# Head norms without array packing, earlier state loads and a reordered ScalarE queue in a hybrid decoder step

**Profile.** The page is one execution under the profiler, slowest core; times in us unless marked ns, Lnnn a source line. Parts: engine busy times, 40 slices in busy tenths (PEclk is TensorE's granted clock), DMA queues, the critical chain, the costliest instruction groups (busy, mean ns, idle before and its releaser), DMA issues.

```text
span 1069.9 us, 21578 instructions
## 1 busy us (share of the span) xinstructions
PE 1042.4 (97%) x8482; PEld 1024.5 (96%) x8482; DVE 679.2 (63%) x875; ACT 513.1 (48%) x689; POOL 88.7 (8%) x152
## 2 busy tenths in 40 slices
PE   8999999999999998999999999999999999999998
PEld 7999999989898987999999999999999989999997
DVE  5666654478968556866665467666545986666543
ACT  6444443465683544644444364444434464444434
POOL 5800000010001110200000020000001020000001
PEclk9899999999999999999999999999999999999999
DMA  7565655789794422566655558566555436665551
GB/s 221 160 203 177 187 167 189 134 206 185 154 140 156 116 73 67 168 203 181 178 177 178 178 159 250 178 176 177 178 182 171 138 111 200 182 179 177 178 176 41
DMA packets 135062, 177.92 MB, mean 166 GB/s; under 512 B 5806, under 2 KB 120574, under 8 KB 134992
## 3 DMA queue, kind: packets, MB, share of 16 engines
q1 hardware_dynamic: 131600, 165.74, 54.8%
q0 software_dynamic: 3328, 11.38, 3.6%
q10 hardware_dynamic: 80, 0.05, 0.0%
HBM read 171.19 MB, written 6.52 MB: 166 GB/s over the span
## 4 chain that ended last, share of the span: by engine, by line
PE 87%; DVE 7%; ACT 3%; issue 1%; DMA 1%; ACTq 0%; DVEq 0%
PE ps L1547 26%; PE ps L1548 26%; PE ps L1549 26%; PE ps L1373 1%; DVE w_lo L1062 1%; PE ps L1380 1%; ACT w_hi L518 1%; DVE C L648 1%; DMA raw<-in_w_in_even 1%; DVE xw_lo L1083 1%; PE ps L1362 1%; DVE rstd L1089 1%; PE ps L1392 1%; PE ps L1535 0%; DVE x L1071 0%
## 5 line engine op out<-in xcount | busy, mean ns | idle before, releaser
L1062 DVE TENSOR_TENSOR w_lo<-raw,w_hi 128x1024 fp32r<-128x1024 f32 x311 | 381.6, 1229 | 298.5 <-ACT w_hi L518 297.7
L518 ACT CAST w_hi<-raw 128x1024 fp32r<-128x1024 f32 x311 | 324.5, 1049 | 440.7 <-PE ps L1549 417.3
L1547 PE MATMUL ps<-xw_hi,w_hi 128*128 128x264 f32 x1472 | 422.8, 287 | 7.0 <-ACT sg L548 4.6
L1548 PE MATMUL ps<-xw_lo,w_hi 128*128 128x264 f32 x1472 | 421.7, 286 | 0.0
L1549 PE MATMUL ps<-xw_hi,w_lo 128*128 128x264 f32 x1472 | 420.9, 286 | 0.0
L1547 PEld LDWEIGHTS ps<-xw_hi,w_hi 128*128 128x128 f32 x1472 | 279.7, 190 | 10.4 <-issue 7.7
L1549 PEld LDWEIGHTS ps<-xw_hi,w_lo 128*128 128x128 f32 x1472 | 278.9, 189 | 0.0
L1548 PEld LDWEIGHTS ps<-xw_lo,w_hi 128*128 128x128 f32 x1472 | 278.6, 189 | 0.1
L1549 PE MATMUL ps<-a_hi,w_lo 128*128 (+1 forms) x704 | 200.6, 285 | 0.0
L1547 PE MATMUL ps<-a_hi,w_hi 128*128 (+1 forms) x704 | 200.4, 285 | 0.0
L1548 PE MATMUL ps<-a_lo,w_hi 128*128 (+1 forms) x704 | 200.3, 285 | 0.0
(11 more groups left out here) (350 smaller groups left out, 792.9 us busy)
## 6 DMA issues: line engine op xcount, KB each, us to landing
raw<-in_ffn_w_gate SPq DMA_DIRECT2D x88, 512.0 KB, 3.8
raw<-in_ffn_w_up SPq DMA_DIRECT2D x88, 512.0 KB, 3.8
raw<-in_ffn_w_down SPq DMA_DIRECT2D x88, 512.0 KB, 3.4
raw<-in_w_in_even SPq DMA_DIRECT2D x32, 512.0 KB, 7.7
raw<-in_w_out_even SPq DMA_DIRECT2D x8, 512.0 KB, 4.2
raw<-in_pool_w_in SPq DMA_DIRECT2D x8, 512.0 KB, 3.5
out<-SBUFS POOLq DMA_DIRECT2D x4, 512.0 KB, 3.8
PT<-in_x_prompt SPq DMA_DIRECT2D x2, 512.0 KB, 4.3
```

The source lines that it names most:

```text
L518: nc.scalar.copy(w_hi[:, w % SPL, :], raw[:, w % RAW, :]).then_inc(hi_done, 1)
L1062: nc.vector.tensor_tensor(w_lo[:, w % SPL, :], raw[:, w % RAW, :], w_hi[:, w % SPL, :].bitcast(F32), ALU.subtract).then_inc(lo_done, 1)
L1547: mm(out, wh, hi, start=first, stop=False)
L1548: mm(out, wh, lo, start=False, stop=False)
```

**Starting point.**

- median of 3 runs: 1072.97 us (1071.66 to 1074.91)
- the profiled execution: 1071.66 us, its span 1069.9 us
- mean granted TensorE clock: 0.995
- TensorE busy: 1042.4 us (97% of the span), 8482 matmul records
- VectorE busy: 679.2 us (63%)
- ScalarE busy: 513.1 us (48%)
- GpSimd busy: 88.7 us (8%)
- DMA: 177.92 MB, 166 GB/s over the span
- chain that ended last: TensorE 87%, VectorE 7%, ScalarE 3%, DMA 1%

**Computes.**

```python
def l2norm(t):
    return t * lax.rsqrt(jnp.sum(t * t, axis=-1, keepdims=True) + EPS)

def even_mixer(h, s_hg, s_gdn, conv_buf, ...):
    p = h @ w_in                                   # 1024 -> 4104
    ...
    o_a, s_hg_new = hgrn2_recurrence(q_a, k_a, ia, logg, s_hg)       # 4 heads of 128
    o_a = rmsnorm(o_a, hg_norm_w) * jax.nn.sigmoid(oga)
    conv = jax.nn.silu(short_conv(concat([conv_buf, qkv])))          # 4 taps
    qb, kb, vb = jnp.split(conv, 3, axis=-1)
    qb = l2norm(heads(qb)) * GDN_HEAD_DIM ** -0.5
    kb = l2norm(heads(kb))
    g = -jnp.exp(a_log) * jax.nn.softplus(a + dt_bias)
    beta = jax.nn.sigmoid(bb)
    o_b, s_gdn_new = gated_delta_recurrence(qb, kb, vb, g, beta, s_gdn)   # 4 heads of 128
    o_b = rmsnorm(o_b, gdn_norm_w) * jax.nn.silu(z)
    y = concat([o_a, o_b]) @ w_out
```

**Modification.** The sums of squares for the norms, which put the result of a head on a strip of 32 partitions with four matmuls side by side in the array, now put eight (or four) rows on partitions 0 to 7 by matmuls that accumulate into one region. The factors are spread by matmuls over all 128 rows instead of 32-row strips; `RN` and `RN2` are set to zero once for that. ScalarE's Silu of the value channels moves ahead of the gate exponentials, and the roundings of slots 9 and 10 move behind the gate's Ln. GpSimd issues the state loads without waiting for the projection's slots.

```diff
-        part_sel = sb("part_sel", [P, 48])
-        qscale = sb("qscale", [P, 1])
+        esel = sb("esel", [P, 8, 8])
+        emean = sb("emean", [P, 8, 8])
+        qscale = sb("qscale", [8, 1])
...
             tap0(4)
-            slots(6, 7)
+
             act.wait_ge(st("gate_rows"), 1)
             A.activation(GB[:, 6, :], GB[:, 7, :], ACT.Sigmoid).then_inc(st("gate_act"), 1)
             link(A.activation(GB[:, 1, :], GB[:, 0, :], ACT.Abs))
             link(A.activation(GB[:, 3, :], GB[:, 1, :], ACT.Exp, scale=-1.0))
-            slots(7, 8)
             A.activation(ab8[:, 2:3], ab8[:, 1:2], ACT.Exp)
             A.activation(GB[:, 4, :], GB[:, 3, :], ACT.Ln, bias=1.0).then_inc(st("gate_act"), 1)
-            slots(8, 10)
+            slots(6, 10)
...
             A.copy(SMALL[:, 0:32], ps[:, 6, 0:32]).then_inc(st("gb_tok"), 1)
+            act.wait_ge(st("conv"), 2)
+            A.activation(C[:, 8:12, :], C[:, 8:12, :], ACT.Silu).then_inc(st("conv_silu"), 1)

             act.wait_ge(st("gb_rows_mm"), 1)
             A.activation(SMALL[:, 96:128], ps[:, 7, 0:32], ACT.Exp)
...
-            A.activation(RN[:, :], ps[:, 7, 0:TOK], ACT.Sqrt, bias=eps[:, 0:1]).then_inc(st("norm_root"), 1)
+            A.activation(RN[0:8, :], ps[0:8, 7, 0:TOK], ACT.Sqrt, bias=eps[0:8, 0:1]).then_inc(st("norm_root"), 1)
             slots(18, 22)
-            act.wait_ge(st("conv"), 2)
-            A.activation(C[:, 8:12, :], C[:, 8:12, :], ACT.Silu).then_inc(st("conv_silu"), 1)
...
             pe.wait_ge(st("bs"), 1)
-            for y in range(2):
-                for h in range(4):
-                    ins = mm(ps[32 * h:32 * h + 32, 7, 0:TOK], part_sel[:, 16 - 16 * y:48 - 16 * y], hn[:, 4 * y + h, :],
-                             start=y == 0, stop=y == 1)
+            for d in range(8):
+                ins = mm(ps[0:8, 7, 0:TOK], esel[:, d, :], hn[:, d, :], start=d == 0, stop=d == 7)
             ins.then_inc(st("norm_ss"), 1)
...
                 for h in range(4):
-                    rows, one = slice(32 * h, 32 * h + 32), 32 * h + 4 * t0
-                    ins = mm(ps[:, 4 + h, 0:TOK], ident[rows, one:one + 1].broadcast_to([32, P]), RN[rows, :],
+                    ins = mm(ps[:, 4 + h, 0:TOK], ident[:, t0 + h:t0 + h + 1].broadcast_to([P, P]), RN[:, :],
                              start=True, stop=True)
                 ins.then_inc(st("norm_bc"), 1)
...
             def mean_squares(y, bank):
                 pe.wait_ge(st("norm_sq"), y + 2)
-                for h in range(4):
-                    ins = mm(ps[32 * h:32 * h + 32, bank, 0:TOK], ones[:, 0:32], hn[:, 4 * y + h, :], start=True,
-                             stop=True)
+                for d in range(4):
+                    ins = mm(ps[0:4, bank, 0:TOK], emean[:, d, 0:4], hn[:, 4 * y + d, :], start=d == 0, stop=d == 3)
                 ins.then_inc(st("norm_ss"), 1)

             def factors(y, f):
...
                 for h in range(4):
-                    rows = slice(32 * h, 32 * h + 32)
-                    ins = mm(ps[:, 4 * y + h, 0:TOK], ident[rows, 32 * h:32 * h + 1].broadcast_to([32, P]), f[rows, :],
-                             start=True, stop=True)
+                    ins = mm(ps[:, 4 * y + h, 0:TOK], ident[:, h:h + 1].broadcast_to([P, P]), f, start=True,
+                             stop=True)
                 ins.then_inc(st("norm_bc"), 1)
...
+            link(G.memset(RN[:, :], 0.0))
+            link(G.memset(RN2[:, :], 0.0))
...
-            link(G.memset(part_sel[:, :], 0.0))
-            G.memset(part_sel[:, 16:32], 1.0).then_inc(st("consts"), 1)
-            pool.wait_ge(st("consts"), 4)
+            link(G.memset(esel[:, :, :], 0.0))
+            link(G.memset(emean[:, :, :], 0.0))
+            for d in range(8):
+                G.memset(esel[:, d, d:d + 1], 1.0)
+                ins = G.memset(emean[:, d, d:d + 1], 1.0 / DH)
+            ins.then_inc(st("consts"), 1)
...
-            pool.wait_ge(used, S_PROJ + 3)
             load_state(0)
-            pool.wait_ge(used, S_PROJ + 7)
             load_state(1)
-            pool.wait_ge(used, S_PROJ + 11)
             pool.wait_ge(st("conv_hist_T"), 1)
             load_state(2)
+            load_state(3)
             G.memset(KTf[:, 128:256], 0.0).then_inc(st("qk_zero"), 1)
             pool.wait_ge(st("crow"), 1)
             pool.dma_start(conv_p[0, 0], CROW[0:3, :]).then_inc(st("conv_rows_out"), 16)
             pool.dma_start(conv_s[0, :, CONV - 2, :], CROW[3:11, :]).then_inc(st("conv_rows_out"), 16)
-            load_state(3)
```

More of the change, by code:

```diff
@@ L467, in even_scalar @@
             act.wait_ge(st("qk_n"), 2)
-            A.activation(RN[:, :], ps[:, 0, 0:TOK], ACT.Sqrt, bias=eps[:, 0:1], scale=1.0 / DH).then_inc(st("norm_root"), 1)
+            A.activation(RN[0:4, :], ps[0:4, 0, 0:TOK], ACT.Sqrt, bias=eps[0:4, 0:1]).then_inc(st("norm_root"), 1)
             act.wait_ge(st("o_mm"), 1)
@@ L474, in even_scalar @@
             act.wait_ge(st("norm_ss"), 3)
-            A.activation(RN2[:, :], ps[:, 6, 0:TOK], ACT.Sqrt, bias=eps[:, 0:1], scale=1.0 / DH).then_inc(st("norm_root"), 1)
+            A.activation(RN2[0:4, :], ps[0:4, 6, 0:TOK], ACT.Sqrt, bias=eps[0:4, 0:1]).then_inc(st("norm_root"), 1)
             samples_stored(act, (4, 5))
@@ L743, in even_vector @@
             dve.wait_ge(st("norm_root"), 1)
-            link(V.reciprocal(RN[:, :], RN[:, :]))
-            V.tensor_scalar(RN[:, :], RN[:, :], qscale[:, 0:1], None, ALU.mult).then_inc(st("norm_r"), 1)
+            link(V.reciprocal(RN[0:8, :], RN[0:8, :]))
+            V.tensor_scalar(RN[0:8, :], RN[0:8, :], qscale[:, 0:1], None, ALU.mult).then_inc(st("norm_r"), 1)
             slots(18, 20)
@@ L962, in gated @@
                     dve.wait_ge(st("gates"), 2)
-                f = (RN, RN2)[y][:, :]
+                f = RN2[0:4, :] if y else RN[0:4, :]
                 V.reciprocal(f, f).then_inc(st("norm_r"), 1)
@@ L1774, in _ @@
             link(G.memset(qscale[:, :], 1.0))
[L1775 to L1780, removed]
+            G.affine_select(out=qscale[:, :], in_=qscale[:, :], compare_op=ALU.is_ge, fill=DH ** -0.5, base=-4,
+                            pattern=[[0, 1]], channel_multiplier=1).then_inc(st("consts"), 1)
             link(G.memset(SEL[:, :, :], 1.0))
```

**Forecast.** Until 330 us TensorE is nearly full, so its waits and added work count: 2.5 + 2.4 + 3.6 + 3.7 - 1.0 + 1.5, about +12.5, small gaps absorbing one: +11.5, 1084.5 us, range 1079 to 1090.

**Effect.** Change in run time: +1.1%.

The changed kernel takes 1083.58 us (median of four runs, 1083.27 to 1085.7) against 1072.61 us before. The ratio is 1.0106, with a 95% interval of 1.0093 to 1.0119: about 11 us slower. The profiled execution took 1083.4 us (span 1081.7 us) against 1071.66 us. The whole difference lies between 232 and 432 us, in the even mixer.

A forecast was written before the change was run, and what follows sets the result against it.

The forecast's parts named there:

- the stall ahead of weight slot 8: Slot 9's rounding behind the Ln: eviction about 5 us late, slot 8 some 3 us late, partly absorbed; net +1.5 us.
- the Silu's wait: Before the query/key sums: last tap, Silu and table load leave TensorE empty about 3.7 us, some 1 us already idle.
- query/key sums: Eight matmuls for the query/key sums of squares, each running alone: from 1.1 to 3.6 us, +2.5 us.
- query/key factors: Two groups of four small matmuls in the projection's full queue, +1.2 us each: +2.4 us.
- output norms: Three groups of four small matmuls in the dependent tail behind the recurrences: +3.6 us.
- The unpacked matmuls: Small matmuls in sums, factors and mean squares, each alone instead of four sharing the array: +2.5, +2.4 and +3.6 us.
- packed group of four: Four factors or mean squares side by side: an estimated 0.55 us, becoming 1.8 us unpacked.
- small gaps: Small idle gaps of TensorE absorb one us of the summed +12.5, leaving +11.5 us.
- The state loads: Issued 16 to 34 us sooner, they compete for the same DMA engines near slot 8; within the net +1.5 us.
- The saved table load: ScalarE's saved Silu table load was not on the path; no gain was counted for it.

**Why the prediction of 1084.5 us held, and which of its steps did not.**

The kernel was forecast at 1084.5 us, 11.5 us slower, and took 1083.58 us, 11 us slower. The direction and the three large causes were right, but the close sum is in part luck: one term was far too low and the others too high. In the lag between the two traces, the stall ahead of weight slot 8 left 4.9 us where 1.5 was forecast; the Silu's wait and the query/key sums together left 4.0 us (forecast 5.2), the query/key factors 1.6 us (2.4) and the output norms 2.2 us (3.6). The terms of the forecast also add up to 12.7 us and not, as it had it, to about 12.5.

The main cause is the order of ScalarE's queue, 7.0 to 7.5 us (measured with the matmuls unpacked and packed); next come the unpacked small matmuls, 5.2 to 5.8 us; the early state loads alone won 1.8 us. Taken in turn, 1072.65 us became 1070.85 with the early loads, 1076.63 with the unpacked matmuls added, and 1083.58 with the queue moves added.

**The unpacked matmuls: right in mechanism and nearly in size.** The prediction took 0.45 us for an unpacked float32 matmul from the price of the model's norm matmuls and expected 2.5 us more for the query/key sums, 2.4 us for the query/key factors and 3.6 us in the output norms, 8.5 us in all. Measured between the starts of neighbouring instructions, the sums went from 1.03 to 3.66 us (+2.63), four factors from 0.66 to 1.58 us (+0.92 each time, +1.84 where 2.4 was forecast), and the output norms lost 1.0, 1.1 and 1.25 us in three steps (3.4 us), together 7.9 us. The estimate for a packed group of four, half of eight packed sums, was too low: it was 0.66 and not 0.55 us. The whole price, with the queue moves undone, was 5.8 us. In the traces of the two kernels that give it, 1.2 us was taken up between the sums and the Gram matrices, where the packed kernel had 0.84 us of idle time, as the prediction expected of small gaps; another 1.3 us was the clock, as the packed kernel took 5.55 us from slot 0 of the output projection to the second factors, at a granted clock of 0.59, and the unpacked one 4.26 us at 0.79. The Trainium skill's page "TensorEngine Tiling (Array Packing)", section Tiling Modes, says that the four 32-column tiles of a 128-row array work independently of each other, and its section Overview puts the gain at up to four times. This trace agrees: eight float32 sums took 1.03 us in strips and 3.66 us one after the other, 3.6 times as long; the four factors, in strips of 32 rows, gained less, 1.58 against 0.66 us or 2.4 times.

**The Silu ahead of the gate exponentials: right in mechanism, the wait shorter than forecast.** The prediction said that ScalarE would wait for VectorE's last convolution tap, then do Silu and a table load, and hold TensorE for 3.7 us, of which 1 us was idle anyway. TensorE waited 2.63 us at that copy, since the first stall had it arrive 4.2 us later than in the kernel before (277.78 us at the gates instead of 273.60) and the last taps began only 3.1 us later (276.38 us instead of 273.27). No run showed the full 3.7 us: with the Silu moved the wait was 2.38 to 3.33 us. The idle 1 us behind the sums was gone in the changed kernel, and it did not return when the Silu was put back alone. With the Silu alone put back the kernel took 1081.12 us, 2.5 us less; the forecast was a net 2.7.

**The roundings behind the gate's Ln: the chain right, the size wrong.** The prediction had VectorE waiting for the rounding of slot 9, an eviction 5 us late and TensorE idle for some 3 us at slot 8, and then let about half of this vanish into idle time that it put down to busy DMA engines: a net 1.5 us, with the early state loads as a cost included. VectorE did wait 5.18 us, the eviction came 4.9 us late (240.22 to 245.12 us), and TensorE was idle for 3.86 us. But what was to absorb it was small (the idle time near 255 us fell from 1.39 to 0.80 us, and 0.78 us at 270 us vanished), and in the kernel before that wait near 255 us was for an eviction of VectorE, which had been busy without a break for 5.7 us, not for a DMA; only the 0.78 us hung on a weight load, which took 9.25 us. Behind the wait at slot 8 TensorE ran at a granted clock of 0.50 from 246 to 250 us, with 19 matmuls in four microseconds instead of 35. The lag was 5.80 us at slot 13 and still 4.94 us three slots later. With only the old order of the roundings put back the kernel took 1079.5 us, 4.1 us less. This is the step that failed: it priced a wait by its length alone and trusted in slack, where the wait also cost about 2.5 us, most of it as half clock. The Trainium skill's page "TensorE: Matmul & The Clock Gate", Part 1, says that the gate of TensorE's clock has two states, 1.2 and 2.4 GHz, and is set by how busy the engine has been; the trace agrees with the levels (0.50, and steps of 0.22 us in place of 0.12 us between weight matmuls).

**The state loads: wrong in sign.** The prediction counted them among the rivals for the DMA engines, as a cost within its 1.5 us. Issued early (6 to 35 us sooner) in the kernel before, with nothing else changed, they made it faster, 1070.85 us against 1072.65 us, and put back late in the changed kernel they made it slower by 2.7 us. With them early, TensorE's waits for evictions in the projection fell from 3.3 to 2.3 us in the kernel before. How much of the 2.7 us is theirs and how much is the clock, which dropped at the sums in that run (5.34 us for work of 3.66 us), the runs do not separate.

**What no step had: the clock in the output norms.** The kernel before ran its first slot of the output projection at a granted clock of 0.79 (stretch of 8 us), the changed one at 1.00, and so won back 1.18 us between that slot and the second factors. The unpacked matmuls had shortened the idle time before that slot (2.44 to 1.92 us) and filled part of the tail. That they caused the full clock was not shown: with both queue moves undone and the matmuls still unpacked, the wait was the same 1.92 us and the clock was 0.79 again. All three traces with packed matmuls had the lowered clock there (0.79, 0.79 and 0.59, behind waits of 2.43 and 2.44 us), and four of the five with unpacked ones had not.

**The saved table load** of the Silu was on no path, as forecast: ScalarE was idle for 4.99 us just ahead of the moved Silu.

**What to carry to other kernels.**

Where an engine works in program order for several consumers, an instruction that is moved ahead of a prefetch or of a small copy hands its own wait to all that stands behind it: look in the timeline for who needs the next items in that queue, and when. Price an idle stretch of TensorE by what comes after it too, for here 3.86 us of waiting left TensorE 5.8 us behind. Small matmuls that each use a strip of the array took 0.28 to 0.42 of the time side by side (1.03 against 3.66 us for eight, 0.66 against 1.58 us for four). Alone, a narrower output or fewer partitions in a reciprocal bought nothing back: an unpacked matmul took about 0.46 us with 8 output rows, and the reciprocal 1.79 us on 8 partitions and 1.80 us on 128.

**What the runs showed of the hardware.**

Waits of similar length were followed by different clocks. Ahead of the same sums, a wait of 2.38 us was followed by a granted clock of 0.65 over the next four microseconds, and one of 2.63 us by 1.00; the sums took 5.34 and 3.66 us. Ahead of the output projection, the same wait of 1.92 us was followed by 0.79 in one kernel and 1.00 in four others. Two kernels that differ in one edit can therefore differ by 1 to 2 us that do not belong to that edit, and this may be why the single edits (4.1, 2.5 and 5.2 us back, 2.7 us lost) do not add up exactly to the whole.
